# A hybrid decoder layer on eight cores: the first group's order of work rearranged

**Profile.** The page is one execution under the profiler, slowest core; times in us unless marked ns, Lnnn a source line. Parts: engine busy times, 40 slices in busy tenths (PEclk is TensorE's granted clock), DMA queues, the critical chain, the costliest instruction groups (busy, mean ns, idle before and its releaser), DMA issues.

```text
span 763.2 us, 16402 instructions; the slowest of 8 cores (760.3 to 763.2 us)
## 1 busy us (share of the span) xinstructions
PE 700.3 (92%) x6336; PEld 550.3 (72%) x6336; DVE 425.0 (56%) x666; ACT 275.4 (36%) x419; POOL 187.7 (25%) x152
## 2 busy tenths in 40 slices
PE   1638699999999999999999999999999999999993
PEld 0527588888888888868878759687587776886961
DVE  5446567676767676636443555255544545544454
ACT  3123344444444443345232532315423254232321
POOL 3033102021303030311051322413315033160420
PEclk9959999999999999999999999999999999999998
DMA  9999623349623233399982013130030210301112
GB/s 203 201 221 215 144 81 101 90 101 188 141 91 96 69 97 96 88 185 180 175 163 53 15 56 99 43 118 20 30 125 15 84 42 15 125 15 58 69 70 109
DMA packets 33102, 77.94 MB, mean 102 GB/s; under 512 B 4593, under 2 KB 7153, under 8 KB 33026
## 3 DMA queue, kind: packets, MB, share of 16 engines
q1 hardware_dynamic: 22050, 55.37, 24.4%
q0 software_dynamic: 10976, 21.53, 18.7%
HBM read 71.41 MB, written 17.56 MB: 117 GB/s over the span
## 4 chain that ended last, share of the span: by engine, by line
PE 83%; DMA 5%; DVE 4%; issue 4%; ACT 3%; SPq 1%; POOL 0%; DVEq 0%; POOLq 0%; ACTq 0%
PE bigB L264 29%; PE bigA L264 27%; PE bigA L274 7%; PE bigB L274 6%; PE ps L315 2%; DMA ws<-w_units 2%; PE pk L327 2%; DMA r<-r 1%; PE tp L338 1%; PE bigA L380 1%; DMA ro<-ro 1%; DVE r L635 1%; PE ps L469 1%; PE tp L492 1%; PE ps L471 1%
## 5 line engine op out<-in xcount | busy, mean ns | idle before, releaser
L264 PE MATMUL bigB<-hR,ws 128*128 128x256 bf16 x1600 | 186.2, 276 | 0.0
L264 PE MATMUL bigA<-hR,ws 128*128 128x256 bf16 x1472 | 171.1, 275 | 6.1 <-DMA ws<-w_units 4.4
L264 PEld LDWEIGHTS bigB<-hR,ws 128*128 128x128 bf16 x1600 | 156.2, 99 | 22.9 <-issue 3.6
L264 PEld LDWEIGHTS bigA<-hR,ws 128*128 128x128 bf16 x1472 | 143.5, 99 | 27.0 <-issue 8.6
L1058 ACT ACTIVATE ra<-ps 128x1024 bf16<-128x1024 f32 x60 | 61.3, 1021 | 82.0 <-PE ps L315 82.0
L1287 POOL TENSOR_TENSOR ra<-r 128x1024 bf16<-128x1024 f32 x16 | 37.6, 2348 | 152.4 <-DMA r<-r 141.1
L264 PE MATMUL bigB<-GR,ws 128*128 128x256 bf16 x544 | 63.8, 277 | 1.4 <-DVE GR L812 1.0
L264 PEld LDWEIGHTS bigB<-GR,ws 128*128 128x128 bf16 x544 | 53.6, 99 | 10.3 <-issue 3.5
L715 DVE TENSOR_TENSOR ra<-ra,maskF 128x1024 bf16<-128x1024 bf16 x60 | 54.0, 900 | 11.9 <-ACT ra L1058 11.8
L264 PE MATMUL bigA<-GR,ws 128*128 128x256 bf16 x480 | 54.9, 273 | 1.3 <-DVE GR L823 0.8
L264 PEld LDWEIGHTS bigA<-GR,ws 128*128 128x128 bf16 x480 | 46.4, 98 | 8.1 <-issue 2.8
(11 more groups left out here) (165 smaller groups left out, 1030.9 us busy)
## 6 DMA issues: line engine op xcount, KB each, us to landing
ws<-w_units POOLq DMA_DIRECT2D x18, 1024.0 KB, 16.4
x<-x SPq DMA_DIRECT2D x27, 512.0 KB, 4.1
r<-r SPq DMA_DIRECT2D x64, 128.0 KB, 2.3
out<-x SPq DMA_DIRECT2D x15, 512.0 KB, 3.2
hscr<-hR SPq DMA_DIRECT2D x8, 512.0 KB, 3.8
yscr<-ys SPq DMA_DIRECT2D x16, 256.0 KB, 3.2
hR<-hscr SPq DMA_DIRECT2D x8, 512.0 KB, 4.4
ys<-yscr SPq DMA_DIRECT2D x16, 256.0 KB, 2.6
```

The source lines that it names most:

```text
L264: m = e.matmul(p[:, c * 256:(c + 1) * 256], lhsT=w[:, k, c * 128:(c + 1) * 128], rhs=src[:, k, :], start=(k == 0), stop=(k == 7))
```

**Timings so far.**

| | before |
|---|---|
| median of 3 runs | 765.95 us |
| profiled execution | 764.77 us |
| its span on the slowest core | 763.2 us |
| TensorE busy (matmuls) | 700.3 us, 92% of the span |
| VectorE, ScalarE, GpSimd busy | 56%, 36%, 25% |
| TensorE busy in 30 to 40 and 40 to 50 us | 3.65 and 1.34 of 10 us |
| TensorE busy in 70 to 80, 80 to 90, 90 to 100 us | 6.92, 6.11, 10.00 of 10 us |
| TensorE's granted clock in 40 to 50 and 50 to 60 us | 0.50 and 0.67 |
| DMA engines' busy share, each ten us from 20 to 90 us | 0.93 to 1.09 |

**Reference program.**

```python
h = rms_norm(x, norm_w)
q = rope(a_q, positions)                 # 16 heads of 64, from h @ w_in
k = rope(a_k, positions)                 # 2 key heads
v = a_v
o_a = sliding_window_attention(q, k, v, a_sinks) * silu(a_gate)     # window 128
y_a = o_a @ w_a_proj
o_b = rms_norm(gated_linear_attention(b_q, b_k, b_v, log_a)) * silu(b_gate)
y_b = o_b @ w_b_proj
merged = sigmoid(m_a) * y_a + sigmoid(m_b) * y_b
out = rms_norm(x + merged @ w_out, final_norm_w)
```

**Modification.** Another order in group 0.

In the first group the gate projection stands in slot 0, as in the other groups, ahead of the queries of group 1. The transpose of block 3, with the square, variance, power and norm that lead to it, is moved from ahead of the first scores into slots 0 and 1. The second half of the angles and its three sines are computed within group 0 (after slots 1 and 3 on VectorE, in slot 4 on ScalarE). The load of the second positions, the load of block 4 and the store of the tables are issued later, and the stores of `h` start in group 2. On GpSimd the key sum comes ahead of the power `rs(3)`, and the loads of `ga` 1 and `ma` 0 change places. The helpers themselves are unchanged.

```diff
@@ dense_order
-            o += [("Q", 2), ("KV", 1), ("GA", 0), ("Q", 3), ("MA", 0), ("GA", 1), ("MA", 1)]
+            o += [("GA", 0), ("Q", 2), ("KV", 1), ("GA", 1), ("MA", 0), ("Q", 3), ("MA", 1)]
@@ TensorE, before the first scores
             Q(1)
-            hT(3)
             scores(0)
...
@@ TensorE, slots 0 to 6
-                            GA(2 * g)
-                        else:
-                            Q(2)
+                        GA(2 * g)
...
-                        if 0 < g < NG - 1:
+                        if g < NG - 1:
                             hT(2 * g + 3)
...
-                            KV(1)
...
-                            GA(0)
+                            Q(2)
...
-                            Q(3)
+                            KV(1)
...
-                            MA(0)
+                        GA(2 * g + 1)
...
-                            GA(1)
+                            MA(0)
...
-                        elif g > 0:
+                        else:
                             Q(2 * g + 3)
@@ VectorE, before the first mask
             angles_b(0)
-            angles_a(1)
             var(2)
             h(2)
             rope_q(0)
             kv(0)
-            var(3)
-            h(3)
-            angles_b(1)
             rope_q(1)
@@ VectorE, slots
-                            rope_q(2)
+                        silu_a(2 * g)
...
-                            silu_a(0)
+                            rope_q(2)
...
+                        if g == 0:
+                            kv(1)
...
-                            rope_q(3)
+                        silu_a(2 * g + 1)
...
-                        elif g > 0:
+                        else:
                             rope_q(2 * g + 3)
...
                     if k < 63:
                         mask(k + 1)
-                    if sl == 0 and 0 < g < NG - 1:
+                    if k == 0:
+                        var(3)
+                    elif k == 1:
+                        angles_a(1)
+                    elif k == 3:
+                        angles_b(1)
+                    if sl == 0 and g < NG - 1:
                         h(2 * g + 3)
@@ ScalarE, before the first exponential
-            sq(3)
             hT(2)
-            hT(3)
-            e.wait_ge(s["v_tab"], 22)
-            e.activation(out=tt[1], in_=tt[3], func=AF.Sin)
-            e.activation(out=tt[0], in_=tt[3], func=AF.Sin, scale=-1.0)
-            e.activation(out=tt[5], in_=tt[4], func=AF.Sin).then_inc(s["a_tab"], 1)
             e.activation(out=sinkexp[:], in_=sink_cols, func=AF.Exp).then_inc(s["a_sinkexp"], 1)
@@ ScalarE, slots
+                        if g == 0:
+                            sq(3)
+                        tanh_ga(2 * g)
...
-                        if 0 < g < NG - 1:
+                        if g < NG - 1:
                             hT(2 * g + 3)
...
+                        if g == 0:
+                            e.wait_ge(s["v_tab"], 22)
+                            e.activation(out=tt[1], in_=tt[3], func=AF.Sin)
+                            e.activation(out=tt[0], in_=tt[3], func=AF.Sin, scale=-1.0)
+                            e.activation(out=tt[5], in_=tt[4], func=AF.Sin).then_inc(s["a_tab"], 1)
+                        tanh_ga(2 * g + 1)
...
-                            tanh_ga(1)
+                            tanh_ma(0)
@@ GpSimd
             rs(2)
+            wload("ga", 1)
+            rot_q(0)
+            rot_k(0)
             wload("ma", 0)
-            rot_q(0)
             rs(3)
-            rot_k(0)
-            wload("ga", 1)
             rot_q(1)
             wload("ma", 1)
@@ copies (SyncE)
             x_load(2)
-            e.dma_start(out=pos_in[1].bitcast(I32), in_=pos[1]).then_inc(s["dpos1"], 16)
             x_load(3)
             swap_q(0)
             swap_k(0)
+            swap_q(1)
+            e.dma_start(out=pos_in[1].bitcast(I32), in_=pos[1]).then_inc(s["dpos1"], 16)
             x_load(4)
-            swap_q(1)
             x_load(5)
-            h_store(0)
-            e.wait_ge(s["a_tab"], 3)
-            for i, k in enumerate((5, 1, 0)):
-                e.dma_start(out=tabs[i], in_=tt[k]).then_inc(s["dtab"], 16)
             for g in range(NG):
...
-                if g + 1 < NG:
-                    h_store(g + 1)
+                if g == 2:
+                    h_store(0)
+                if g >= 2:
+                    h_store(g - 1)
...
                     swap_k(g + 1)
+                    if g == 0:
+                        e.wait_ge(s["a_tab"], 3)
+                        for i, k in enumerate((5, 1, 0)):
+                            e.dma_start(out=tabs[i], in_=tt[k]).then_inc(s["dtab"], 16)
...
+            h_store(NG - 1)
             h_reload(3)
```

More of the change, by code:

```diff
@@ L539, in tensor_program @@
                         else:
-                            Q(3)
+                            KV(1)
                     elif sl == 4:
                         oT(g, 1)
-                        if g > 0:
-                            GA(2 * g + 1)
-                        else:
-                            MA(0)
+                        GA(2 * g + 1)
                         if 0 < g < NG - 1:
@@ L920, in vector_program @@
                     elif sl == 1:
-                        if g > 0:
-                            silu_a(2 * g)
-                        else:
-                            rope_q(2)
+                        silu_a(2 * g)
                     elif sl == 2:
@@ L927, in vector_program @@
                             y_a(2 * g - 2)
-                        else:
-                            kv(1)
                     elif sl == 3:
                         if g == 0:
-                            silu_a(0)
+                            rope_q(2)
                     elif sl == 4:
-                        if 0 < g < NG - 1:
+                        if g == 0:
+                            kv(1)
+                        elif not last:
                             rope_q(2 * g + 2)
                     elif sl == 5:
-                        if g > 0:
-                            silu_a(2 * g + 1)
-                        else:
-                            rope_q(3)
+                        silu_a(2 * g + 1)
                         if 0 < g < NG - 1:
@@ L945, in vector_program @@
                             y_a(2 * g - 1)
-                        else:
-                            silu_a(1)
                     elif sl == 7:
@@ L956, in vector_program @@
                         oT(g - 1, 3)
-                    elif sl in (2, 4, 6) and k != 2:
+                    elif sl in (2, 4, 6):
                         oT(g, sl // 2 - 1)
-                    elif k == 3:
-                        oT(0, 0)
                     if k < 63:
                         mask(k + 1)
-                    if sl == 0 and 0 < g < NG - 1:
+                    if k == 0:
[5 more added lines that the diff above has]
+                    if sl == 0 and g < NG - 1:
                         h(2 * g + 3)
@@ L1192, in scalar_program @@
                     if sl == 0:
-                        if g > 0:
-                            tanh_ga(2 * g)
+                        if g == 0:
+                            sq(3)
+                        tanh_ga(2 * g)
                         if last:
@@ L1206, in scalar_program @@
                             tanh_ma(2 * g)
-                        else:
-                            tanh_ga(0)
                     elif sl == 3 and last:
```

**Estimate beforehand.** In the first 94 us TensorE waits for rotary copies, a GpSimd sum, VectorE and ScalarE, with DMA full. Gains 8.1 + 2.4 = 10.5 us, less 0.5: 765.95 - 10.0 = 756.0 us, 8 in 10 between 751.5 and 761.0.

**Effect.** The edit saved 0.76% of the run time.

The changed kernel took 761.11 us (median), the kernel before 765.95 us. Run against run it is faster by 0.76%: the ratio is 0.9924, with a 95% interval from 0.9898 to 0.9949. The others of the changed kernel lie further apart (757.52 to 762.29 us) than those of the kernel before (764.73 to 766.57).

A forecast was written before the change was run, and what follows sets the result against it.

The forecast's parts named there:

- 0.5 taken off: Whole kernel: 0.5 us subtracted from the 10.5 us gain for weights or copies landing late.
- The start: Start of group 0: first probability product at about 43.3 us instead of 51.43, 8.1 us earlier.
- The start kept: Through group 0: the 8.1 us lead adds to 2.4 us from a shorter group, 10.5 us together.
- slot 6: Inside group 0: without a projection it cost TensorE a 3.89 us wait at its end; now it has one.
- a gain from taking stores off the DMA engines: Group 0: two stores of hidden activations leave the full DMA engines; no size given.
- The group: First product to gate projection of group 1: 40 us instead of 42.5, counted as 2.4 less, despite added VectorE and ScalarE work.
- The copies that were feared: Slots 1 and 2: late positions and input block hold VectorE and ScalarE, weights land after 90 us; 768 us; slower 0.04.
- Behind the group: After group 0: TensorE is nearly gapless, so the lead is kept, giving 756.0 us.

**Why the prediction was right on the way and, at its edge, on the range, and 4 to 5 us too far.**

The forecast was 756.0 us, within 751.5 to 761.0: 8.1 us from an earlier start, 2.4 from a shorter first group, 0.5 taken off. The median of 761.11 us stands 0.11 us past the end of that range; the ratio of 0.9924, on 765.95 us, gives 760.1, just inside it.

The main cause of the gain is that the first probability product starts 8.6 us earlier (mean of the cores, 51.4 to 42.8 us), and that the new order of the projections lets TensorE keep it. The main cause of what is missing is the second rotary table inside the first group: with the table alone put back ahead of the first scores the kernel took 756.15 us instead of 761.11 (ratios to the kernel before 0.9868 and 0.9924, with intervals that do not meet).

**The start: right, for part of the reason.** The forecast was 8.1 us, since only one score, exponential and mask would be left behind the key sum; the slowest core showed 9.23 us, the mean of the cores 8.6. The chain behind the key sum was slightly longer than counted (1.91 us for 1.5 on the slowest core); the extra came from the key sum itself, which ended at 40.29 us instead of 41.82 and had been taken as fixed. It was said that norm, angles and sines stood in the way and that moving them into the group brings the start. They stood in the way only because the power of the fourth block waited behind the rotary sum on GpSimd. With that one instruction put ahead of the sum in the kernel before, and all table work left where it was, the first product already started at 43.0 to 44.3 us: VectorE did the norm and the angles between 31 and 37 us, while the rotary sum waited for copies.

**The start kept: right, but not explained.** The forecast assumed that a lead at the start passes through the group, and spoke of slot 6 alone. The early start by itself made the kernel slower, 768.7 us: the copies of the third query unit (a unit is one query projection of 256 tokens) took some 20 us to land among the stores in full DMA engines, the eviction of the fourth from its PSUM bank waited for them, and the second gate projection stood 6 to 8 us. Two parts of the change cure this, each by itself. With the early start and the table work ahead of the scores (medians, and ratios to the kernel before):

| | copies early | copies put off |
|---|---|---|
| projections in the old order | 768.7 us (1.0035) | 760.57 us (0.9930) |
| projections in the new order | 756.6 us (0.9882) | 756.15 us (0.9868) |

(The new order here includes the fourth block's norm in slot 0 and the exchange of two weight loads; which of these does how much was not tried.) Putting the stores off shortens the wait for the copies; the new order, which puts four slots instead of three between the third and fourth query unit and both of them later, makes their lateness almost harmless. With the new order the later copies bring nothing that these runs can tell apart (the two intervals overlap), so a gain from taking stores off the DMA engines, which the forecast named without a number, does not show.

**The group: wrong, this is the step that failed.** 40 us were counted from the first product to the gate projection of the next group, 2.4 less than before (42.54 less 40 is 2.5); the slowest core took 48.10, which is 5.56 more than the 42.54 before, and the mean of the cores 2.5 more. The extra work on VectorE and ScalarE was named, but taken as hidden. VectorE runs in order and had no room (busy 8.63 us of the ten from 60 to 70): with the angles ahead of it the sixth mask came late and TensorE waited 2.44 us on all cores, then on three cores another 2.56 to 2.75 us for the transpose of the fifth block, and the next projection ran in good part at the lower clock (4.5 to 5.8 us on the eight cores instead of 3.66; on the slowest 5.79 us at a granted clock of 0.62). The table loads on ScalarE were not on the path: the exponential behind them was done at 74.2 us, and its product came at 80.81, straight behind the projection that TensorE had begun at 75.18. The wait of slot 1, left without a projection, was not the step that failed: it is 2.85 to 4.61 us in the changed kernel (1.55 before), but 2.85 to 4.77 with the table put back too. In that kernel the group took 38.6 to 40.9 us on the eight cores, the 40 that had been counted, and the time was the 756 that had been forecast, for another kernel than the one it was forecast for.

**VectorE against GpSimd: not foreseen.** Part of the loss was chance between two engines. Where a rotary sum ran on GpSimd, a VectorE operation with two inputs in SBUF stood until the sum was over: the third mask took 1.67 us (slowest core) where it takes 0.41, the fifth block's norm 3.45 where it takes 1.28. The norm was that long (3.37 to 3.45 us) on the three cores that waited another 2.56 to 2.75 us for the transpose, and on no other. The Trainium skill's page "SBUF — State Buffer", section "SBUF: two separate sides", calls the port pair that the two engines share an "exclusive lock, not a bandwidth split", held for a whole instruction; the trace agrees, with 1.67 for 0.41 us in the one direction, and 3.36 for 2.35 us for a sum that met the norm in the other. At small distances the records don't tell which of the two will stand: the norm that took 3.45 us is recorded 0.03 us ahead of its sum. Whether a sum hit the mask depended on when its copies landed, and so differed from core to core. On the slowest core the longer wait (4.11 us for 2.85) was followed by a projection of 6.03 us, at a granted clock of 0.60, instead of 3.66. With the two sums held until mask and norm were done, and nothing else changed, mask and norm took 0.41 and 1.28 us on all cores, the spans of the eight cores closed up to 754.2 to 755.8 us in the profiled execution, and the kernel took 758.31 us. By the ratios (0.9894 for 0.9924) that is some 2 us back, but their intervals overlap, so this gain is not settled. One of the two collisions was only moved: the held sum now stood in the way of the angles, one step of which took 2.38 us for 0.49, and on five cores the fourth product waited 2.2 us behind them. Whether the two cures add up was not tried; in part they are the same, since with the table put back the norm ran ahead of its sum and took 1.28 us on every core.

**The copies that were feared: harmless.** The strongest way to a slower kernel that the forecast named was positions, a late input block and the last weights holding VectorE and ScalarE for some 5 us in each of two slots. In the trace of the slowest core the angles began at 52.75 us, right behind the mask ahead of them; the square of the late block did wait 3.51 us for its copy, but the exponential behind it was done at 56.0 us, four before its product's turn; and the last merge gate projection (85.75 us) did not wait for weights.

**Behind the group: right.** The lead is kept to the end. On the profiled slowest cores 669.2 us followed the gate projection of group 1 before, and 669.3 us after.

**What to carry to other kernels.**

When a chain is cut at the front, look at once for what the stage behind it will run into: here the same early start cost 2.7 us or gained 9, depending on whether the next stage asked for its copies early or late. Work moved from in front of a stage into it is free only if the engine that takes it has idle time in program order there; the idle time that it had in front may be the better place, once the one instruction that held it up is out of the way. With eight cores and one metric, a collision that hits some cores costs in full, so read the stage's start on every core before crediting a mean. Holding one engine back to clear another's path needs a look at what it will meet next.

**What was not expected of the hardware.**

- A wait can be paid twice, when the granted clock falls to the lower of its two levels (1.2 for 2.4 GHz) behind it. Behind 2.85 us of wait the query projection of slot 2 took 3.7 us on cores 1, 3 and 6 of the changed kernel (granted clock 1.00 on core 1); behind 4.1 to 4.6 us it took 5.9 to 6.0 on cores 0, 2 and 5 (0.60 on cores 0 and 5). The wait alone doesn't settle it: with the sums held, 2.85 us on every core led to 3.7 us on five cores and 5.0 to 5.3 on three.
- A copy of 128 KB within SBUF, 2.3 us from issue to landing as the median of the whole kernel, took 12.5 us in the median from 44 to 80 us among stores and weight loads (the kernel before with the power moved alone), and 7.8 us with the stores put off as well.
